# Reordering the end of the token mixer: sample keys, sample states and output-projection columns

## What was changed

Four things move, and nothing is added or removed. On TensorE the sample keys (with their `take(0, 1)`) go ahead of the second half of the gc projection. On ScalarE the copy of the sample keys goes ahead of the copy of the turned keys. On VectorE the update with the sample states goes ahead of the three y_low subtractions; it stood behind the second. In W_out, column block 1 of half 0 runs whole before the mean averages; rows 0 and 1 of column block 0 of half 1 run between the mean and the variance averages; and only rows 0 and 1 of column block 1 are left between the variance averages and the wait for the last y_low.

```diff
--- before.py
+++ after.py
@@ -880,9 +880,9 @@
                 project_half(gc, 0, False)
                 scores(1, 0)
                 turn_keys(1)
-                project_half(gc, 1, False)
                 b = take(0, 1)
                 sample_keys(b)
+                project_half(gc, 1, False)
                 chunk_states(1, 1)
                 sample_states(1, 2)
 
@@ -921,16 +921,15 @@
                 take(2, 1)
                 b = take(3, 1)
                 retained(1, b, 5)
-                w_out_columns(1, 0, range(0, 2))
+                w_out_columns(1, 0)
                 b = take(3, 1)
                 pe.wait_ge(s["co_sb"], l * 2 + 2)
                 average_packed(c_o[1], b, 16, "cmean_ps")
-                w_out_columns(1, 0, range(2, 4))
+                pe.wait_ge(s["y_low"], l * 5 + 3)
+                w_out_columns(0, 1, range(0, 2))
                 b = take(3, 1)
                 pe.wait_ge(s["csq_sb"], l * 2 + 2)
                 average_packed(c_sq[1], b, 32, "cvar_ps")
-                pe.wait_ge(s["y_low"], l * 5 + 3)
-                w_out_columns(0, 1, range(0, 2))
                 w_out_columns(1, 1, range(0, 2))
                 pe.wait_ge(s["y_low"], l * 5 + 5)
                 w_out_columns(0, 1, range(2, 4))
@@ -1332,9 +1331,9 @@
                 for h in range(2):
                     nc.scalar.activation(c_sq[0][:, h], c_sq[0][:, h], ACT.Exp, scale=-0.5).then_inc(s["cvar_root"], 1)
                 mixer_highs(14)
-                keys(1, 1)
                 sample_keys(1, 0)
                 free(act, 0, 1)
+                keys(1, 1)
                 act.wait_ge(s["y_c"], l * 4 + 2)
                 projected(13)
                 nc.scalar.activation(quad4(c_g), quad(2), ACT.Silu)
@@ -1883,12 +1882,11 @@
                 mixer_lows(14)
                 scores_done(1, 0)
                 states_done(1, 1)
+                sample_states_done(1, 2)
                 for k in range(0, KC - 2, 2):
                     dve.wait_ge(s["y_high"], l * 5 + k // 2 + 1)
                     TT(ysT[:, 1, k:k + 2, :], y32[:, k:k + 2, :], ysT[:, 0, k:k + 2, :].bitcast(f32), ALU.subtract)\
                         .then_inc(s["y_low"], 1)
-                    if k == 2:
-                        sample_states_done(1, 2)
                 mixer_lows(15)
                 dve.wait_ge(s["cmean_ps"], l * 2 + 2)
                 TT(c_o[1][:, :, 0:SEQ], c_o[1][:, :, 0:SEQ], ps[:, 6:8, :], ALU.subtract)
```

## The program it belongs to

```python
for l in range(DEPTH):                       # DEPTH = 2
    proj = jnp.einsum('btd,de->bte', x, w_in[l])
    xa, ga, qb, fb, vb, gb, qc, kc, vc, gc = jnp.split(proj, pts, axis=-1)
    ya, ... = _rglru_mixer(xa, ga, ...)      # 256 wide
    yb, ... = _hgrn2_mixer(qb, fb, vb, gb, ...)   # 256 wide
    yc, ... = _retention_mixer(qc, kc, vc, gc, ...)  # 512 wide
    y_mix = jnp.einsum('bte,ed->btd', jnp.concatenate([ya, yb, yc], axis=-1), w_out[l])
    x = _layernorm(ALPHA * x + y_mix, ln1_g[l], ln1_b[l])
    x = _layernorm(ALPHA * x + _moe(x, ...), ln2_g[l], ln2_b[l])

# retention, per chunk of 128 tokens
scores = jnp.einsum('bthk,bshk->bhts', q, k) * D[None]
o = jnp.einsum('bhts,bshv->bthv', scores, v) + jnp.einsum('bthk,bhkv->bthv', q * q_dec[None, :, :, None], S)
S_new = jnp.exp(L * log_gamma)[None, :, None, None] * S + jnp.einsum('bshk,bshv->bhkv', k * k_dec[None, :, :, None], v)
# over the heads: o = (o - mean) * rsqrt(var + GN_EPS); y = o * silu(gc)
```

## Baseline

| | before |
|---|---|
| median of 3 runs | 1479.78 us |
| the profiled execution's own time | 1478.2 us |
| its span | 1476.4 us |
| mean granted TensorE clock | 0.913 |
| PE busy | 1253.4 us (85%) |
| VectorE (DVE) busy | 1003.6 us (68%) |
| ScalarE (ACT) busy | 806.1 us (55%) |
| PE L897 (W_out) matmuls | 960 |
| share of L897 in the chain that ended last | 8% |
| share of L631 in that chain | 17% |

### Profiler output for the unedited kernel

How to read it: one execution, slowest core, us unless ns; L and a number is a source line. 1 busy time by engine, 2 the same in 40 slices (tenths; PEclk the granted TensorE clock), 3 DMA queues, 4 the chain that set the end, 5 groups by cost and what they waited for, 6 DMA issues and landing times.

```text
span 1476.4 us, 23232 instructions
## 1 busy us (share of the span) xinstructions
PE 1253.4 (85%) x8184; PEld 1104.8 (75%) x8184; DVE 1003.6 (68%) x1284; ACT 806.1 (55%) x875; POOL 172.9 (12%) x176
## 2 busy tenths in 40 slices
PE   6999999995399999999179999999935999999960
PEld 6999889895287777777179998988934877777750
DVE  3588534457288888886845985353663888888958
ACT  3544324322288888886326444153124888888851
POOL 5012322000700000000200132220011000000011
PEclk8999989897599999999579999899967999999985
DMA  9544421241699999997401233213336999999933
GB/s 266 181 138 142 119 90 58 73 160 57 214 354 395 389 388 390 391 389 282 172 26 62 66 93 103 89 58 104 129 100 233 393 384 386 397 385 395 405 116 137
DMA packets 124525, 321.52 MB, mean 218 GB/s; under 512 B 12058, under 2 KB 57824, under 8 KB 124320
## 3 DMA queue, kind: packets, MB, share of 16 engines
q1 hardware_dynamic: 102288, 248.02, 45.9%
q10 hardware_dynamic: 11728, 42.11, 7.8%
q0 software_dynamic: 10432, 30.36, 6.2%
HBM read 278.17 MB, written 42.31 MB: 217 GB/s over the span
## 4 chain that ended last, share of the span: by engine, by line
PE 55%; DVE 16%; issue 13%; ACT 7%; DVEq 3%; DMA 3%; ACTq 1%; POOL 1%; POOLq 0%; SPq 0%
PE ps L631 17%; PE ps L1059 9%; PE ps L897 8%; DVE ws L1962 5%; PE ps L639 5%; PE ps L1036 5%; ACT ws L1376 3%; DVE ws_more L1962 2%; PE ps L682 2%; DVEq L2088 1%; PE ps L1018 1%; POOL xd L563 1%; ACT L1447 1%; DVE x L1927 1%; DMA xd<-x,di 1%
## 5 line engine op out<-in xcount | busy, mean ns | idle before, releaser
L1036 PE MATMUL ps<-ws,XeT 128*128 128x512 f32 x1152 | 277.1, 397 | 1.4 <-DVE XeT L2098 1.4
L631 PE MATMUL ps<-xsT,ws 128*128 128x260 f32 x2112 | 270.1, 291 | 8.5 <-DVE ws L1557 4.9
L631 PEld LDWEIGHTS ps<-xsT,ws 128*128 128x128 f32 x2112 | 265.6, 196 | 13.6 <-issue 8.1
L1036 PEld LDWEIGHTS ps<-ws,XeT 128*128 128x128 f32 x1152 | 216.0, 190 | 48.0 <-issue 2.1
L1962 DVE TENSOR_TENSOR ws<-raw,ws 128x1024 fp32r<-128x1024 f32 x128 | 152.2, 1220 | 14.6 <-ACT ws L1376 13.3
L1578 DVE TENSOR_TENSOR ws<-raw,ws 128x1024 fp32r<-128x1024 f32 x64 | 89.3, 1430 | 88.3 <-ACT ws L1122 86.8
L1376 ACT ACTIVATE ws<-raw 128x1024 fp32r<-128x1024 f32 x128 | 129.6, 1055 | 22.1 <-PE ps L1059 15.6
L897 PE MATMUL ps<-ws,xsT 128*128 128x256 f32 (+1 forms) x960 | 123.2, 291 | 1.2 <-DVE xsT L1888 1.2
L897 PEld LDWEIGHTS ps<-ws,xsT 128*128 128x128 f32 (+1 forms) x960 | 115.2, 179 | 7.8 <-issue 2.9
L1962 DVE TENSOR_TENSOR ws<-raw_a,ws 128x1024 fp32r<-128x1024 f32 x96 | 111.9, 1217 | 4.1 <-ACT ws L1376 3.8
L1376 ACT ACTIVATE ws<-raw_a 128x1024 fp32r<-128x1024 f32 x96 | 98.7, 1058 | 14.0 <-PE ps L1036 14.0
(11 more groups left out here) (365 smaller groups left out, 1814.6 us busy)
## 6 DMA issues: line engine op xcount, KB each, us to landing
raw<-in_exp_w_up SPq DMA_DIRECT2D x96, 512.0 KB, 8.5
raw<-in_exp_w_gate SPq DMA_DIRECT2D x64, 512.0 KB, 8.4
raw<-in_w_in SPq DMA_DIRECT2D x56, 512.0 KB, 5.2
raw_b<-in_exp_w_gate SPq DMA_DIRECT2D x48, 512.0 KB, 8.6
raw_a<-in_exp_w_down SPq DMA_DIRECT2D x48, 512.0 KB, 5.3
raw_b<-in_exp_w_down SPq DMA_DIRECT2D x48, 512.0 KB, 7.9
raw_a<-in_exp_w_up SPq DMA_DIRECT2D x32, 512.0 KB, 8.5
raw<-in_exp_w_down SPq DMA_DIRECT2D x32, 512.0 KB, 8.6
```

The costliest lines, as they stand in the source:

```text
L631: op = nc.tensor.matmul(ps[:, b + 2 * c + th, 0:HALF], w[a][:, k, c * P:(c + 1) * P], xsT[:, bb, 4 * half + k, th * HALF:(th + 1) * HALF], ...
L1036: op = nc.tensor.matmul(ps[:, 2 * e + m, :], XeT[:, bb, e, 2 * q + kk, :], w[a][:, kk, :], start=q + kk + i3 == 0, stop=q == 3 and kk == 1 ...
```

## Forecast, written ahead of the run

TensorE was taken as the limit in the last part of each layer's mixer. Terms of 6.3 + 3.3 + 0.7 = 10.3 us a layer, 20.6 us for both, gave 1500 us, range 1489 to 1507.

## Measured

Change in run time: +1.6%.

| | before | after |
|---|---|---|
| median | 1478.99 us (4 runs beside it) | 1502.18 us (1498.11 to 1504.51) |
| ratio to before | 1 | 1.0156, 95% interval 1.0136 to 1.0177 |
| span of the profiled execution | 1476.4 us | 1504.4 us |
| PE busy | 1253.4 us | 1263.0 us |
| DVE busy | 1003.6 us | 1004.0 us |

The kernel is slower by 23 us. The work is the same. The profiled execution of after (1506.27 us) lies above its median, so the two traces are 28 us apart, 5 us more than the medians. In all its 21 executions the changed kernel took 1498.11 to 1506.76 us.

A forecast was written before the change was run, and what follows sets the result against it.

The forecast's parts named there:

- Sample keys ahead of the second gc half: TensorE, each layer's mixer: the second gc half waits behind the sample keys for VectorE's bank release, about 2.5 us later, TensorE idle.
- Sample-state update ahead of the first y_low subtraction: VectorE: the update waits for the sample-state matmuls, so the first subtraction and W_out start later; 6.3 us taken.
- upper case of 7 us: First y_low subtraction near 268.8 instead of 261.80, 7 us late; 5.8 us if the gate's Silu hides its table load.
- Fewer W_out matmuls between the variance averages and the last y_low: TensorE, W_out: thirty matmuls (3.6 us) instead of sixty (7.1 us) cover a 6.8 us chain; 3.3 us idle.
- Clock: TensorE: longer and additional idle stretches lower the granted clock, costing another 0.5 to 1.5 us a layer; 0.7 in the sum.
- Pass-through: The delay should reach the kernel's end, as the rest of the layer hangs on these matmuls.
- The VectorE time set free buys nothing: VectorE being free later gains nothing, since no wait of TensorE ended on it there.
- The longer cover of the mean averages: TensorE, W_out: the mean averages get a longer cover, but did not stall before; no gain counted.
- The sum: 6.3 + 3.3 + 0.7 = 10.3 us a layer, 20.6 us for both layers.
- the first move: Sample keys ahead of the second gc half on TensorE: that half about 2.5 us later.
- the second move: VectorE's sample-state update ahead of the first y_low subtraction: W_out waits for it, 6.3 us taken.

## Looking back

### Why the prediction was right, and which of its sizes were off

The forecast was 1500 us, between 1489 and 1507; the kernel took 1502.18 us, 1.0156 of the time before (1.0136 to 1.0177). The main cause of the slowdown is waiting: TensorE, which was almost always busy there, now idles some 9 us more in each layer, 18 of the 28 us by which its profiled execution is longer than the old kernel's. The rest is mostly TensorE's lower granted clock, some 7.6 us in the two layers. Each move put alone into the old kernel made it slower, by 0.42%, 0.96% and 0.75%, with intervals that all lie above 1. The step that missed by most is the price of the clock, and two others were off in size.

**Sample keys ahead of the second gc half: 2.5 us forecast, right for the start, too small in effect.** The half started 5.05 us behind the scores instead of 2.57, which is the 2.5 us. But behind the 2.1 us of idle time its 48 matmuls took 7.49 instead of 5.98 us; the granted clock was 0.58 from 255 to 258 us. The prediction had carried the old 5.98 us over. With this move alone in the old kernel, the half took 7.52 us and W_out started 3.8 us later.

**Sample-state update ahead of the first y_low subtraction: the start of W_out 6.3 us later forecast, 8.0 measured.** The mechanism was right: W_out waited 5.4 us for the subtraction behind the update, where it had waited 0.5. The Silu's table load did not hide behind the longer half; it began 0.1 us after that half had ended (261.11 us), so the forecast's own upper case of 7 us was the one to take, and the 1.5 us of the slower half came on top, less 0.8 us by which the sample-state matmuls followed the half more closely, plus a pause of 0.3 us on VectorE behind the update. With this one move taken back out of the changed kernel, W_out started 4.2 us earlier and the ratio was 1.0104 (1.0070 to 1.0139), against 1.0156 (1.0136 to 1.0177); the two intervals just touch.

**Fewer W_out matmuls between the variance averages and the last y_low: 3.3 us of idle time forecast, 2.7 measured.** The cover of thirty matmuls was as forecast (3.8 us). The chain it covers took 6.3 us, from 306.55 to 312.81, instead of 6.7: ScalarE's table load ended 0.2 us behind the averages, and 0.6 us behind them in the kernel before. (The forecast had taken 293.34 us for the end of the averages, which is the start of the matmuls behind them; the averages ended at 293.49.)

**Clock: 0.5 to 1.5 us a layer forecast, 5.4 measured in the trace, 3.8 after what comes back.** This is the step that was mis-sized. In the trace the clock fell four times in layer 0: behind the 2.1 us gap, in the 5.4 us gap, under the last of 32 one-column matmuls, and behind the 2.7 us gap; in layer 1 it stayed up behind the last. Against that, the transposes and the 48 matmuls behind the first layer-norm gap ran 1.6 us faster a layer; there the clock stayed up. That the gaps are the cause where they stand was shown by unread matmuls placed into them: the gc half went from 7.5 back to 6.0 us, the first 60 matmuls of W_out in layer 1 from 9.36 to 7.31 us (8.64 in the old kernel), and the 156 matmuls behind the last wait in layer 0 from 21.42 to 18.69 us. The kernel as a whole took 1.0128 of the old time (1.0103 to 1.0152), which overlaps the changed kernel's interval; its profiled execution was 8.1 us shorter, the median 5.4. The slower sixty matmuls behind the one-column ones stand behind no gap, and what makes the clock fall there is open. So the size of the clock's part in the median is not settled; the traces put it at 3 to 4 us a layer, net.

**Pass-through: right.** Nothing further down took the delay up. Where the last 36 expert matmuls of layer 1 start, the trace is 28.05 us later (1445.85 against 1417.80), and the spans differ by 28.0 us. The expert pairs keep their step of about 37.7 us in both.

**The VectorE time set free buys nothing: right.** The update moved off the way of later subtractions, and no wait of TensorE there had ended on it. The longer cover of the mean averages bought nothing either, as they had not waited.

**The sum.** 10.3 us a layer were forecast and 11.6 measured by the medians (23.2 / 2). The undersized delays (1.7 us at W_out, of which 1.5 are clock; 1.6 us more of net clock behind it) less 0.6 us of idle time at the end give 13.0 us, near the 13.2 us that the two traces differ by between the scores and the second transposes of a layer. The medians lie closer together than the two profiled executions, by 5 us in all. So part of the nearness of 1500 to 1502 is luck: by the traces the sum was 2.9 us a layer too small, by the medians 1.3.

The moves do not add: by the ratios they cost 6.2, 14.2 and 11.1 us alone and 23.1 together. Two reasons show. With the first move, W_out already waits 1.21 us on VectorE's chunk states (0.54 without), which the second move's delay then covers. And the clock penalties overlap: the first 60 W_out matmuls were slow in the old kernel too (9.94 us in layer 0, 8.64 in layer 1), so a second cause for a low clock there costs little more. How much each of the two takes of the 8 us is open, and so is how much of the 8 us is scatter.

### What to carry to other kernels

On an engine that is busy throughout, a new wait can be paid in full, as here, where nothing further down took the delay up. So price an order by following the one chain that ends the wait, including what is inserted into it on other engines. For TensorE add the matmuls behind each new gap at the lower clock: here a gap of 2.1 us cost 2.1 plus 1.5 us, in both layers, while one of 2.7 us cost 2.8 us more in one layer and 0.1 in the other. A cover shortened from sixty to thirty matmuls is safe only if the chain under it is shorter than the thirty; it took 6.3 us against 3.8.

### What the hardware showed that was not expected

The granted clock fell not only behind idle time. TensorE was busy without a break from 272.80 us on, and the clock fell under the last of 32 one-column matmuls (1.00 from 285 to 288 us, 0.52 from 288 to 294 us), so that the sixty W_out matmuls behind them took 9.81 us, where 7.3 us is full speed (7.31 for sixty others with unread matmuls in front of them). It did so in layer 0 of the kernel before too (0.77 from 279 to 282 us), but not in its layer 1, where the 32 took 3.63 us. In the changed kernel with the three gaps filled, it stood at 0.50 under eight-row matmuls with 512 columns in layer 1 (5.45 us) and not in layer 0 (3.67 us).

The same program got different clocks in its two layers: in the kernel before, the first 60 matmuls of W_out took 9.94 us in layer 0 and 8.64 us in layer 1, with nearly the same waits around them (1.46 and 0.54 us, 1.45 and 0.67 us). The Trainium skill says, in the page TensorE: Matmul & The Clock Gate, Part 1: The HAM clock gate, that the same kernel can show different counts of slow matmuls from run to run. The trace here is of one execution of each kernel, so it does not count slow matmuls from run to run, but the times of the changed kernel go the same way: one run took 1498.11 us at a mean clock of 0.911, another 1506.27 us at 0.904. The 9.94 and 8.64 us show the same kind of difference between two layers of one execution.

The Trainium skill's page TensorE: Matmul & The Clock Gate also says, in Part 1: The HAM clock gate, that in three measured kernels the clock gate had two levels only, half and full. The windows agree: wherever the clock holds steady they read 0.50 or 1.00, and a reading such as 0.58 is a mean over a step (0.54 from 254 to 255 us, 1.00 from 258 on).

A matmul of two float32 tables ran as two matmuls of the full column count (22 for 11 calls), each 0.43 us for 512 columns at full clock (4.46 us for ten of them in a row). A filling is to be sized from that.
